# Expert down-rows of a routed feed-forward, summed in two halves of 64 experts with two tokens to a tile

### Which function is being tuned?

```python
act = gelu(einsum('tkd,td->tk', peer_u[e], hx))
return einsum('tk,tkd->td', g * act, peer_v[e])
```

### What was edited?

A down-tile holds 64 experts of two tokens (t and t+16 of a group of 32) in place of 128 experts of one. A block's down-rows thus come in two halves, each of 64 tiles and 16 steps over all 128 tokens: half 0 for experts 0 to 63, half 1 for the rest. Half 0 runs in the second half of the leg in which the block's dots run; half 1 runs in the first half of the next leg. So leg 1 gets 64 down-tiles, legs 2 to 8 keep 128 (64 of the older block, then 64 of the newer), and leg 9 has 64. The number of tiles, bytes and matmuls of the down-rows is the same in all.

In mid-leg, at head `turnover` (the fifth of 8 heads, the second in leg 4), DVE does GELU for the first 64 dots; one head later it weighs them, waits until the older block's 64 tiles are summed and empties `py`; another head later PE turns the weights over. PE starts the newer block only after `py` is emptied. SP loads x and stores the result there too, between its loads of `w_out` and `peer_w_q`.

```diff
 MIX = {"start": 1, "projected": [2, 3, 4, 5], "states": 6, "gated": 7, "picked": 11,
-       "heads": [11, 12, 13, 13, 14, 15, 16, 17], "values": 18, "x1": 19, "h2": 20, "queries": [21, 22], "routing": 27}
+       "heads": [12, 13, 14, 15, 16, 16, 16, 18], "values": 19, "x1": 20, "h2": 21, "queries": [22, 23], "routing": 28}
...
+def turnover(b):
+    return 1 if is_first(b) else 4
...
         def legs(eng, leg):
+            for n in range(2 * NB + 2):
+                l, b = divmod(n, NB)
+                mixers = n < 2 * NB
+                leg(min(l, 1), b if mixers else None, mixers, LANDU * (n - 1) if 1 <= n <= 2 * NB else None,
+                    divmod(n - 2, NB) if n >= 2 else None, n)
+        def tiles(n):
+            return (HE if n == 1 else 0), LANDV * (n - 1) - LANDV // 2
...
@@ gpsimd
-                        if r0 == NR:
-                            pool.wait_ge(S["idx_moved"], 1 if u is None else 2)
+                    if v_ is not None and r0 < HE:
                         for r in range(r0, r0 + 4):
                             pool.wait_ge(S["mixed"], r - NR + 1)
-                            fetch_v(r, idxT)
+                            fetch_v(r, idxP[(g - 1) % 2], 1)
+                    if u is not None and r0 >= HE:
+                        if r0 == HE:
+                            pool.wait_ge(S["idx_moved"], 4)
+                        for r in range(r0, r0 + 4):
+                            if r - off >= NR:
+                                pool.wait_ge(S["mixed"], r - NR + 1 - off)
+                            fetch_v(r, idxP[g % 2], 0)
@@ scalar
+                        for lo, at in ((0, 0), (64, HS)):
+                            a.activation(wm[e % 2][lo:lo + 64, 31:WML].rearrange("p (j i s) -> p j i s", j=4, s=33)[:, :, :, at],
...
+                        if u is not None and h == turnover(b) + 2:
+                            turned(0, pw[:, 1536:1664])
                         columns(mix_by(b, "heads", h))
+                        if u is not None and h == turnover(b):
+                            squashed(0)
...
-                    columns(mix_by(b, "routing"))
+                    for _ in range(2):
+                        columns(mix_by(b, "routing"))
@@ tensor
+                        if m == HS and v_ is not None:
+                            t.wait_ge(S["xn_ready"], 1)
...
-                                at = 31 + 33 * (NWM * j + i) - m
+                                at = 31 + 33 * (NWM * j + i) - m % HS
...
-                                              start=m == 0, stop=m == NSTEP - 1)
+                                              start=m == HS, stop=m == HS - 1)
...
+                        if u is not None and h == turnover(b) + 2:
+                            weights_turned(pw[:, 1536:1664], 0)
                         mix(mix_by(b, "heads", h))
@@ vector
+                def finished():
+                    v.wait_ge(S["mixed"], HE)
+                    v.wait_ge(S["x1_loaded"], 16)
+                    link(v.tensor_tensor(py[:, :], py[:, :], g2g[:, :], ALU.mult))
+                    if v_[0] < DEPTH - 1:
+                        v.tensor_tensor(xn, xn, py[:, :], ALU.add).then_inc(S["xn_ready"], 1)
...
+                def final_gain():
+                    if v_ is not None and v_[0] == DEPTH - 1:
+                        v.wait_ge(S["gain_in"], 16)
+                        v.scalar_tensor_tensor(xn, xn, col(RS1), wk[:, 2 * D:3 * D], ALU.mult, ALU.mult).then_inc(S["xo_ready"], 1)
...
                         if h >= 1:
                             scale_p(h - 1)
+                        if u is not None and h == turnover(b) + 1:
+                            weigh(0)
+                            if v_ is not None:
+                                finished()
                         gathered(dots_by(b, "heads", h))
+                        if u is not None and h == turnover(b):
+                            activate(0)
                     scale_p(AH - 1)
                     gathered(dots_by(b, "values"))
+                    final_gain()
...
+                    if u is not None:
+                        v.wait_ge(S["wm_ready"], 2 * NSTEP // NWM - tiles(g)[0] // (2 * NWM))
                     v.tensor_tensor(gw8, cv8, cv8[:, :, 0:1].broadcast_to([128, 8, 16]), ALU.subtract).then_inc(S["top_ready"], 1)
...
-                if v_ is not None:
-                    for i in range(NR):
-                        v.wait_ge(landV[i], v_[2] + 16)
-                    v.tensor_copy(idxT[:, :], idxTn[:, :]).then_inc(S["idx_moved"], 1)
-                    v.wait_ge(S["idx_moved"], 1)
                 if u is not None:
-                    v.tensor_copy(idxTn[:, :], pj[0][:, 0:128]).then_inc(S["idx_moved"], 1)
+                    for half in range(2):
+                        for lo, at in ((0, 0), (64, HS)):
+                            v.tensor_copy(idxP[g % 2][lo:lo + 64, half * HE:(half + 1) * HE].rearrange("p (j m) -> p j m", j=4),
...
+                else:
+                    if u is not None:
+                        gathered(HE)
+                        activate(0)
+                        gathered(HE + 2)
+                        weigh(0)
+                        gathered(HE + 4)
+                    finished()
+                    final_gain()
                 if u is not None:
                     gathered(HK)
-                    activate()
...
+                    activate(1)
+                    weigh(1)
@@ sync
+                    for c0 in (0, 512):
+                        weights(A["w_out"][l], c0, 512)
+                    passed()
+                    for c0 in (0, 512):
+                        weights(A["peer_w_q"][l], c0, 512)
```

More of the change, by code:

```diff
@@ L264, in _, with leg @@
             a.wait_ge(consts, 19)
-            def leg(l, b, mixers, u, v_):
-                spread, mixed = [0], [0]
+            def leg(l, b, mixers, u, v_, g):
+                off, _ = tiles(g)
+                e0 = off // (4 * NWM)
+                spread, mixed, most = [e0], [off // 4], [HS // NWM]
                 def columns(n):
-                    if v_ is None:
+                    if v_ is None and u is None:
                         return
-                    most = min(T // 16, mixed[0] // NWM + 2)
-                    assert -(-n // NWM) <= most, (n, mixed[0])
-                    while spread[0] < most:
+                    ahead = min(most[0], mixed[0] // NWM + 2)
+                    assert n <= mixed[0] or -(-n // NWM) <= ahead, (n, mixed[0])
+                    while spread[0] < ahead:
@@ new lines, in columns, with squashed, turned @@
+                    mixed[0] = max(mixed[0], n)
+                def squashed(half):
+                    a.wait_ge(S["act_pre"], half + 1)
+                    a.activation(wts[:, half * HE:(half + 1) * HE], wts[:, half * HE:(half + 1) * HE], ACT.Tanh,
+                                 scale=GELU_S).then_inc(S["act_th"], 1)
+                def turned(half, src):
+                    a.wait_ge(S["wT_ps"], half + 1)
+                    a.activation(wT[half][:, :], src, ACT.Copy).then_inc(S["wT_sb"], 1)
+                    a.wait_ge(S["wT_sb"], half + 1)
+                    if half == 0:
+                        most[0] = NSTEP // NWM
@@ L432, in mix, with weights_turned @@
                         done[0] += 1
+                def weights_turned(dst, half):
+                    t.wait_ge(S["w_ready"], half + 1)
+                    for lo in (0, 64):
+                        mm = t.matmul(dst[lo:lo + 64, :], wts[:, half * HE:(half + 1) * HE], ident[:, :], start=True, stop=True)
+                    mm.then_inc(S["wT_ps"], 1)
                 def turn(dst, src, last=None):
@@ L644, in leg @@
                     t.wait_ge(S["o_sb"], 2)
+                    if u is not None:
+                        t.wait_ge(S["wT_sb"], 1)
                     for h in range(AH):
@@ L678, in leg @@
                     mix(mix_by(b, "routing"))
+                if not mixers:
+                    mix(HS)
+                    if u is not None:
+                        weights_turned(pw[:, 1536:1664], 0)
                 mix(NSTEP)
@@ L681, in leg @@
                     t.wait_ge(S["routed"], 1)
-                    turn(pj[0][:, 0:128], hT[:, 512:640])
+                    for half in range(2):
+                        for lo in (0, 64):
+                            t.matmul(pj[0][lo:lo + 64, half * 128:(half + 1) * 128], hT[:, 512 + half * HE:512 + (half + 1) * HE],
+                                     ident[:, :], start=True, stop=True)
                 if u is not None:
-                    t.wait_ge(S["w_ready"], 1)
-                    turn(pj[1][:, 0:128], wts[:, :], "wT_ps")
+                    weights_turned(pj[1][:, 0:128], 1)
                 meet(t, "pe")
@@ L1243, in weights, with passed @@
                                  src.rearrange("(k p) c -> p k c", p=128)[:, :, c0:c0 + width]).then_inc(S[f"w_l{n % 2}"], 16)
```

(22 more changed lines are left out.)

165 lines of the change are left out of this document (71 added, 94 removed).

### What did one profiled run look like?

One profiled execution on the slowest core, in us unless ns is written; L12 is line 12 of the kernel. 1 busy time (PEld: TensorE's weight loads), 2 busy tenths in 40 slices (PEclk: granted clock), 3 DMA queues, 4 the chain that ended last, 5 costly groups with the idle time before them and its releaser, 6 DMA issues. The chain is left out here.

```text
span 3742.2 us, 29918 instructions
## 1 busy us (share of the span) xinstructions
PE 1774.1 (47%) x10064; PEld 877.4 (23%) x10064; DVE 2248.3 (60%) x5702; ACT 228.9 (6%) x603; POOL 2322.9 (62%) x2067
## 2 busy tenths in 40 slices
PE   5825425454264623655444452746344552333344
PEld 3325224122141400421232130513032230000000
DVE  5368887746776486734677457764768457544200
ACT  1200100000000000010000000000000100000000
POOL 0015566767776675657677677666767576777554
PEclk9767567676586756777667675767667676566776
DMA  6538888989898999999999899989999898999887
GB/s 237 207 120 281 298 284 327 370 315 404 332 386 309 369 375 376 410 390 400 360 333 379 330 400 343 400 322 378 380 335 388 302 403 337 411 409 409 336 308 254
DMA packets 397100, 1282.59 MB, mean 343 GB/s; under 512 B 34954, under 2 KB 43402, under 8 KB 396690
## 3 DMA queue, kind: packets, MB, share of 16 engines
q0 software_dynamic: 294912, 1073.87, 75.8%
q1 hardware_dynamic: 101172, 201.83, 14.4%
q10 hardware_dynamic: 864, 4.99, 0.3%
HBM read 1272.16 MB, written 8.39 MB: 342 GB/s over the span
## 5 line engine op out<-in xcount | busy, mean ns | idle before, releaser
L724 DVE CUSTOM_DVE_ANT_0 ringU<-ringU,h2g 128x1024 f32<-128x1024 f32 x1024 | 1227.6, 1225 | 862.9 <-DMA ringU<-in_peer_u,idx_g 788.4
L225 POOL DMA_INDIRECT ringV<-in_peer_v,idxT x960 | 1078.3, 1123 | 614.7 <-PE py L427 353.7
L218 POOL DMA_INDIRECT ringU<-in_peer_u,idx_g x960 | 1096.8, 1142 | 442.5 <-issue 280.2
L427 PE MATMUL py<-ringV,wm 128*32 128x512 f32 x4096 | 784.8, 907 | 1069.9 <-DMA ringV<-in_peer_v,idxT 907.3
L427 PEld LDWEIGHTS py<-ringV,wm 128*32 128x32 f32 x4096 | 153.3, 144 | 1573.9 <-issue 1463.4
L492 PE MATMUL pj<-hT,wring 128*128 128x128 f32 (+1 forms) x2560 | 330.3, 296 | 43.3 <-DMA wring<-in_w_in 36.2
L492 PEld LDWEIGHTS pj<-hT,wring 128*128 128x128 f32 (+1 forms) x2560 | 321.3, 205 | 73.2 <-DMA wring<-in_w_in 44.7
L218 POOL DMA_INDIRECT ringU<-in_peer_u,idx_w x64 | 67.6, 1057 | 290.8 <-DVE gate_w L1168 261.9
L435 PE MATMUL pj<-ident,wk 128*128 128x128 f32 x168 | 47.7, 395 | 292.7 <-DVE wk L1060 216.2
L1187 DVE TENSOR_TENSOR wk<-py,g2g 128x1024 f32<-128x1024 f32 x8 | 9.8, 1224 | 269.1 <-PE py L427 265.6
L655 PE MATMUL pj<-wring,mixT 128*128 128x512 f32 x256 | 116.7, 615 | 1.4 <-ACT mixT L286 1.4
(11 more groups left out here) (291 smaller groups left out, 1924.8 us busy)
## 6 DMA issues: line engine op xcount, KB each, us to landing
wring<-in_w_in SPq DMA_DIRECT2D x28, 2048.0 KB, 17.3
wring<-in_w_mod SPq DMA_DIRECT2D x24, 2048.0 KB, 12.0
wring<-in_w_out SPq DMA_DIRECT2D x16, 2048.0 KB, 19.6
wring<-in_peer_w_q SPq DMA_DIRECT2D x16, 2048.0 KB, 15.3
ringU<-in_peer_u,idx_g POOLq DMA_INDIRECT x960, 8.5
ringV<-in_peer_v,idxT POOLq DMA_INDIRECT x960, 7.8
wring<-in_w_in SPq DMA_DIRECT2D x8, 784.0 KB
x_mix<-xs SPq DMA_DIRECT2D x8, 512.0 KB, 18.5
```

The source lines that it names most:

```text
L218: pool.indirect_dma_start(out=ringU[k % NR][:, :], out_offset=None, in_=ux, in_offset=bass.IndirectOffsetOnAxis(ap=idx[:, k:k + 1], axis=0 ...
L225: pool.indirect_dma_start(out=ringV[r % NR][:, :], out_offset=None, in_=vx, in_offset=bass.IndirectOffsetOnAxis(ap=idx[:, 32 * j + m:32 * ...
L427: mm = t.matmul(py[32 * j:32 * j + 32, c * 512:(c + 1) * 512], wm[e % 2][:, at:at + 32], ringV[(4 * m + j) % NR][:, c * 512:(c + 1) * 512] ...
L724: v.tensor_tensor_reduce(out=ringU[k % NR][:, :], in0=ringU[k % NR][:, :], in1=h2g[:, :], scale=1.0, scalar=0.0, op0=ALU.mult, op1=ALU.add ...
```

### What were the times without the change?

| | us |
|---|---|
| median of 3 runs | 3740.99 (3735.95 to 3743.41) |
| the profiled execution | 3744.04 |
| its span, first to last instruction | 3742.2 |
| busy: POOL, DVE, PE | 2322.9, 2248.3, 1774.1 |
| mean granted TensorE clock | 0.691 of full speed |

### What did the forecast say?

It took full DMA engines to bound most legs, all but legs 1 and 9. Its terms, -111.9 + 64 - 6 - 25 = -79 us, took the profiled 3744.04 to 3665, stated as 3662 for the median; range 3612 to 3715.

### Did it help?

The edit saved 4.4% of the run time.

The changed kernel takes 3575.78 us (median of four runs, 3568.73 to 3578.22), beside 3742.2 (3735.95 to 3744.46) for the kernel before: a ratio of 0.956, 95% interval 0.9539 to 0.958. The direction was right. The profiled execution took 3578.22 us, with a span of 3576.2; before it was 3744.04 and 3742.2, so the spans differ by 166.0 us as well, and they can be compared leg by leg.

A forecast was written before the change was run, and what follows sets the result against it.

The forecast's parts named there:

- Legs 2, 3, 5, 6, 7: Among these legs' heads, gains of 9 + 2.5 us less 4 to 7.5: taken as -5 per leg, -25 for five.
- The waits: Among the heads, POOL's two waits for PE's missing steps shrink to one, at the turnover: about 9 us per leg.
- The column: At the routing, the second call of `columns` removes PE's wait for late weights; POOL lost 2.49 us by it.
- What is moved in: Mid-leg, DVE's wait for the older block's tiles, the emptying, GELU in halves, PE's extra turn: 4 to 7.5 us per leg.
- Leg 1: 64 more down-tiles in its second half make its end like legs 2, 3, 5, 6, 7: +61.1, with +3 before, +64.
- Legs 8 and 9: Leg 9 has 16 steps fewer, -111.9 us; at leg 8's end the 8.10 us wait for DVE's emptying goes, -6.
- Leg 4: Turnover at the third head and three heads without a step, but already full (DMA share 1.00): 0.
- The middle legs give more: Rival: both POOL waits go and the turnover hides, about 13.5 us in five legs, -68 for -25: 3619; chance 0.12.
- The middle legs give nothing: Rival: middle legs are at their limit in bytes, turnover costs 3 us in seven legs: -33, 3708; chance 0.25.
- The stop: Rival: the turnover stalls DVE and POOL and both rings refill; at 15 us per leg +51, 3792; chance 0.08.
- the 10 named as the sign of being wrong: Sign of being wrong: DVE waits over 10 us mid-leg ahead of the gate's multiplication of py, DMA share dips behind it.
- It doesn't do what it says: Rival: half 0's tiles come too late, leg 1 grows by up to 112 us, nothing is gained: 3741; chance 0.05.

The follow-up runs named there:

- b2: The kernel before with only the new tables of PE's steps (one at each of the first five heads, none at two, two at the last): 3668.47 us.
- b4: The kernel before with a table that removes only the gap at the first head, keeps the fourth head's, later entries one higher: 3664.77 us.
- b1: The kernel before with only the second call of `columns` ahead of the routing's exponential, against PE's wait for a late column of weights: 3714.29 us.
- b3: The kernel before with the new tables of PE's steps and the second call of `columns`, without halves: 3634.5 us.
- a4: The changed kernel with DVE's emptying of py one head later, PE's first step of the new half still at the eighth head: 3571.1 us.
- c0_again: The changed kernel once more, unaltered, beside two others on the same chip: 3574.49 us.
- c2: The changed kernel with POOL issuing a leg's last eight down-tiles and the next leg's first eight up-tiles by fours in turn: 3575.97 us.

### Why was the prediction right in direction and wrong in size?

**Legs 2, 3, 5, 6, 7, the step that failed.** "The two waits of POOL ... the first pair should shrink to one ... That is worth about one of the two, 9 us", 2.5 for the column, less 4 to 7.5 for what is moved in: -5 a leg. All three terms were mis-sized.
- The waits. I counted the two longest. From the first head to x1 there were 5 in each of the five legs, 20 to 32 us, and after 1 to 4. With the tables alone (b2) the five legs lost 70 us, against 9 x 5 = 45. I let one gap stay with its 9 us; without a gap at the first head, the later gaps cost nothing (b4 beside b2).
- The column. It was costed at the one POOL wait that ended at its late step, 2.49 us. It gave 26 us in b1 and 34 from b2 to b3; in the traces' five legs 18 and 36, 4 to 7 a leg. I had priced the one wait that the view put down to it; POOL's waits for PE in the program fell by 33 us (b1) and 36 (b2 to b3).
- What is moved in. Costed at 4 to 7.5 us a leg. From b3 to the changed kernel, which adds the halves to the same tables and column, the five legs changed by -8, so it cost nothing. DVE's wait at the emptying is there, 4.63 us in leg 3:

```profile
1226.14 1.23 DVE L807 TENSOR_TENSOR py<-py,g2g 128x1024 f32<-128x1024 f32 x1 [4.63 <-PE py L467]
```

POOL around it, timeline of after:

```profile
1222.86 0.94 POOL L222 DMA_INDIRECT ringU<-in_peer_u,idx_g  x1 [0.30 <-issue]
1224.10 0.94 POOL L232 DMA_INDIRECT ringV<-in_peer_v,idxP  x1 [0.30 <-issue]
1225.34 0.93 POOL L232 DMA_INDIRECT ringV<-in_peer_v,idxP  x1 [0.31 <-issue]
```

POOL issues on, every 1.24 us, through DVE's whole wait (1221.5 to 1226.1), so POOL loses nothing there; and a4, which moves the emptying, changes nothing.

Behind these stands one reading that was wrong: that full DMA engines set the pace ("The cover for all of these is the full DMA queue") and POOL's waits are stalls among others. In these legs POOL's issue, 1.24 us a tile and longer at times, is the resource, and 0.6 to 1.0 of what its waits lost came back. Leg 8's 403 GB/s, taken for the full rate, may be POOL's pace too: after the change its issues and gaps there are 316.2 of 325.3 us. No run tried that.

**Leg 1: +51.9 where +64 was forecast.** The growth ahead of the last head's maximum was +3.4 (158.3 to 161.7), as forecast (+3). Behind it, windows after of leg 1 and, for its models, legs 2 and 3, as in the earlier trace rows:

```profile
439.60:639.70 200.10, 94.27 (x496) 41.98 (x496) 128.56 (x371) 9.70 (x25) 148.38 (x130) 0.69 0.99 383
839.00:1040.90 201.90, 93.77 (x502) 41.79 (x502) 128.24 (x370) 10.02 (x25) 148.44 (x129) 0.69 0.99 378
1239.50:1447.50 208.00, 97.26 (x508) 47.07 (x508) 128.21 (x370) 8.60 (x20) 149.43 (x130) 0.69 0.99 380
```

The step "I take leg 1 to become like them" holds: 200.1 beside an average of 202.1 in the five (c0_again's leg 1 as a whole is 4 us longer). But they had become 10.6 us shorter themselves (212.7 in the earlier trace rows), and the forecast took their length of before.

**Legs 8 and 9: -106.6 where -118 was forecast.** PE's timeline of after, the end of leg 8 and leg 9:

```profile
3441.34 3.64 PE L467 MATMUL py<-ringV,wm 128*32 128x512 f32 x16 [6.57 <-DMA ringV<-in_peer_v,idxP]
3444.91 0.69 PE L478 MATMUL pj<-ident,wts 128*64 128x128 f32 x4
3446.92 1.92 PE L467 MATMUL py<-ringV,wm 128*32 128x512 f32 x16 [1.32 <-ACT wm L292]
...
3553.71 3.64 PE L467 MATMUL py<-ringV,wm 128*32 128x512 f32 x16 [6.03 <-DMA ringV<-in_peer_v,idxP]
```

The 16 steps take 110.4 us (3446.92 to 3557.35) where 32 took 218.0, so -107.5 for -111.9. The 8.10 us ahead of the turn are gone: no wait stands at 3444.91, and leg 8 up to leg 9's first step is 326.2 us where it was 333.4, -7.2 for -6. "What follows the last step stays as it is" failed, by the +8 of the tail.

**Leg 4: 0, right** (-0.8). Leg 0 is 3.5 longer; b3, which has before's leg 0, comes to its first dot at 275.8 where before stood at 273.2 and after at 276.7, so most of that is scatter.

**The rivals.** "The middle legs give more" had the right mechanism, both waits gone and the turnover hidden, and stopped at 13.5 a leg (3619), since it too counted two waits. "The middle legs give nothing" had for it the Trainium skill's rule of about 358 GB/s for transfers between HBM and SBUF ("DMA: Bandwidth & Descriptors", "Where 436 GB/s comes from"): the same legs now move 379 to 382, so here it is no limit. The stop did not come: POOL's waits for PE among the heads of leg 3 come to 2.7 us in sum, and DVE's wait ahead of the gate's multiplication to 4.6 to 6.6 us in legs 2, 3, 5, 6 and 7 and to none in legs 4 and 8, under the 10 named as the sign of being wrong. "It doesn't do what it says" did not come either: leg 1 grew by 51.9, not 112, and the last leg has its 16 steps at 6.9 us each.

### What carries over to other kernels?

When one engine issues every transfer in one order, add up its issues, its gaps and its waits over a stage. If issues and gaps alone nearly fill it, expect the waits to count, the short ones too, however full the DMA engines read; a little added work on that engine tells whether they do. Take all waits of the stretch from the view that sums them, not the longest from the timeline, and ask of each gap in the order whether the ring still covers it after what was lost before it. And when other stages serve as models for a changed one, use the length that the change gives them.

### What did the runs show of the hardware that was not expected?

- POOL's issue of one indirect 512 KB tile takes 0.94 us and 0.30 to the next when nothing disturbs it, but 1.12 (up-tiles) and 1.16 (down-tiles) on average over the program; single ones in the middle legs take up to 2.76 us. Two groups of after, shapes, count | busy us, mean ns:

```profile
L232 POOL DMA_INDIRECT ringV<-in_peer_v,idxP x1024 | 1183.9, 1156 | 516.9 <-issue 277.7
...
L222 POOL DMA_INDIRECT ringU<-in_peer_u,idx_g x960 | 1077.1, 1122 | 413.3 <-issue 279.9
```

At 0.94 a leg's 256 issues would be 241 us, where 295 to 302 were busy in legs 2, 3, 5, 6, 7. Full DMA engines do not go with long issues: in leg 8, at share 1.02 and 402 GB/s, an issue took 1.00 on average. What goes with them is a dot on DVE. Timeline of DVE and POOL in leg 3 of after, an issue beside a dot and one beside none:

```profile
1320.90 1.23 DVE L781 CUSTOM_DVE_ANT_0 ringU<-ringU,h2g 128x1024 f32<-128x1024 f32 x1 [0.75 <-DMA ringU<-in_peer_u,idx_g]
1321.00 1.94 POOL L232 DMA_INDIRECT ringV<-in_peer_v,idxP  x1 [5.59 <-PE py L467]
...
1325.23 0.93 POOL L232 DMA_INDIRECT ringV<-in_peer_v,idxP  x1 [0.30 <-issue]
```

Of all 2048 issues, the 412 whose first 0.94 us dots cover to 95% or more took 1.60 on average, and the 1092 that dots cover to less than 5% took 0.99. That the one causes the other was not tried.
- A DMA share of 0.99 did not mean that the DMA engines set the pace: of a little more work per up-tile on POOL, half to four fifths came back in the time.
- POOL's drain at the program's end took 2.19 us in the kernel before and in every kernel made from it, and 8.15 in the changed kernel and those made from it (7.66 in c2); no run tells why.
